# DMA transposes from SyncE in place of TensorE transposes of layer-norm outputs, in a one-layer encoder step

**Trace summary.** How to read it: one execution, slowest core, us unless ns; L and a number is a source line. 1 busy time by engine, 2 the same in 40 slices (tenths; PEclk the granted TensorE clock), 3 DMA queues, 4 the chain that set the end, 5 groups by cost and what they waited for, 6 DMA issues and landing times.

```text
span 5220.9 us, 87442 instructions; the slowest of 8 cores (5205.5 to 5220.9 us)
## 1 busy us (share of the span) xinstructions
PE 4988.6 (96%) x26064; PEld 2310.9 (44%) x26064; DVE 3118.8 (60%) x4857; ACT 1740.8 (33%) x3481; POOL 663.1 (13%) x1049
## 2 busy tenths in 40 slices
PE   6878899999999999999999999999999999999989
PEld 2334344444444444444444444444444444444434
DVE  2446456665665656656666566656656566665654
ACT  1234324233242423424344242332424234242421
POOL 1213002010110102001020010101101010010200
PEclk9899899999999999999999999999999999999999
DMA  9899655544544555444544545545455544545433
GB/s 173 162 224 226 164 195 146 185 152 144 182 145 166 156 183 157 140 159 139 196 151 148 183 124 172 172 148 182 142 170 150 182 158 140 183 144 178 129 131 101
DMA packets 299373, 845.99 MB, mean 162 GB/s; under 512 B 34896, under 2 KB 55696, under 8 KB 298928
## 3 DMA queue, kind: packets, MB, share of 16 engines
q1 hardware_dynamic: 255888, 755.72, 43.4%
q0 software_dynamic: 43040, 84.68, 10.7%
HBM read 847.93 MB, written 77.09 MB: 177 GB/s over the span
## 4 chain that ended last, share of the span: by engine, by line
PE 85%; DVE 6%; DMA 4%; issue 3%; ACT 1%; POOL 0%; another core or an unknown queue 0%; DVEq 0%; SPq 0%; ACTq 0%; POOLq 0%
PE ps_all L675 22%; PE ps_all L700 21%; PE ps_all L680 21%; PE ps_all L726 6%; PE ps_all L830 4%; PE ps_all L809 4%; DMA ringB<-w_big 3%; PE ps_all L778 1%; PE ps_all L714 1%; DVE h L1089 1%; PE ps_all L838 1%; DVE h L1091 1%; DMA small_bf<-ringS 1%; PE ps_all L790 1%; DVE h L1025 1%
## 5 line engine op out<-in xcount | busy, mean ns | idle before, releaser
L700 PE MATMUL ps_all<-ringB,hid 128*128 128x512 bf16 x5632 | 1266.2, 384 | 54.6 <-DMA ringB<-w_big 54.1
L700 PEld LDWEIGHTS ps_all<-ringB,hid 128*128 128x128 bf16 x5632 | 545.6, 99 | 721.5 <-issue 98.0
L1049 DVE SCALAR_TENSOR_TENSOR ft<-ft,ps_all 128x512 f32<-128x512 f32 x704 | 481.3, 684 | 561.9 <-ACT ft L862 559.8
L862 ACT ACTIVATE ft<-ps_all 128x512 f32<-128x512 f32 x704 | 420.4, 597 | 1098.3 <-PE ps_all L675 1096.4
L675 PE MATMUL ps_all<-xh,ringB 128*128 128x512 bf16 x2816 | 685.2, 387 | 31.5 <-DMA ringB<-w_big 31.5
L680 PE MATMUL ps_all<-hf,ringB 128*128 128x512 bf16 x2816 | 670.8, 381 | 19.8 <-DVE ft L1049 19.7
L675 PE MATMUL ps_all<-hf,ringB 128*128 128x512 bf16 x2816 | 679.0, 385 | 0.0
L680 PE MATMUL ps_all<-xh,ringB 128*128 128x512 bf16 x2816 | 667.2, 380 | 0.0
L1025 DVE SCALAR_TENSOR_TENSOR h<-h,ps_all 128x512 f32<-128x512 f32 x384 | 263.3, 686 | 633.3 <-PE ps_all L700 560.7
L1052 DVE TENSOR_TENSOR hid<-ft,ps_all 128x512 bf16<-128x512 f32 x704 | 483.9, 687 | 182.3 <-PE ps_all L680 138.9
L680 PEld LDWEIGHTS ps_all<-hf,ringB 128*128 128x128 bf16 x2816 | 275.3, 98 | 361.9 <-issue 41.2
(11 more groups left out here) (158 smaller groups left out, 4563.7 us busy)
## 6 DMA issues: line engine op xcount, KB each, us to landing
ringB<-big_bf SPq DMA_DIRECT2D x923, 512.0 KB, 4.0
ringS<-small_bf SPq DMA_DIRECT2D x512, 256.0 KB, 4.3
ringB<-w_big POOLq DMA_DIRECT2D x101, 512.0 KB, 19.5
h<-x SPq DMA_DIRECT2D x64, 512.0 KB, 5.4
big_bf<-ringB SPq DMA_DIRECT2D x64, 512.0 KB, 17.8
y<-h SPq DMA_DIRECT2D x64, 512.0 KB, 5.8
xh<-xt POOLq DMA_DIRECT2D x15, 1024.0 KB, 10.9
ringB<-big_bf SPq DMA_DIRECT2D x57, 256.0 KB, 4.6
```

Source lines behind the costliest of these rows:

```text
L700: op = pe.matmul(o, hd[:, f, s * 128:s * 128 + nt], big_slot(e)[:, (f % 4) * 512:(f % 4 + 1) * 512], start=f == 0, stop=f == NF - 1)
L862: act.activation(o, psum[i % NBANK_B][:, 0:width(t)], AF.Tanh, scale=0.5).then_inc(S["FUt"], 1)
L1049: dve.scalar_tensor_tensor(f, f, 1.0, go, ALU.add, ALU.mult).then_inc(S["evac"], 1)
```

**Old kernel.**

| quantity | value |
|---|---|
| time, median of 3 (lowest to highest) | 5234.76 us (5225.57 to 5715.53) |
| profiled execution, its own time | 5222.47 us |
| span of its slowest core | 5220.9 us (all cores 5205.5 to 5220.9) |
| mean granted TensorE clock, all cores | 0.980 to 0.982 |
| busy share of the span | TensorE 96%, VectorE 60%, ScalarE 33%, GpSimd 13% |
| chain that ended last | TensorE 85%, VectorE 6%, DMA 4%, issue 3%, ScalarE 1% |
| DMA | 845.99 MB, mean 162 GB/s; the queue of SyncE 43.4% of 16 engines' span, that of GpSimd 10.7% |

**Computes.**

```python
def _layer_norm(x, g, b):
    mu = jnp.mean(x, -1, keepdims=True)
    var = jnp.mean(jnp.square(x - mu), -1, keepdims=True)
    return (x - mu) * lax.rsqrt(var + LN_EPS) * g + b

def _swiglu(x, wg, wu, wd):
    return (jax.nn.silu(x @ wg) * (x @ wu)) @ wd

def _layer(x, p, ...):
    h = _layer_norm(ALPHA * x + 0.5 * _swiglu(x, ffn1_wg, ffn1_wu, ffn1_wd), ln1_g, ln1_b)
    z = h @ w_in                      # q, k, v, x_lru, gate_lru
    attn = windowed attention of q, k, v (chunks of 64, window 128, sinks, rotary)
    hs = rglru(causal_conv(x_lru))    # gates by sigmoid, linear scan over time
    lru = hs * gelu(gate_lru)
    mix = concatenate([attn, lru]) @ w_out
    h = _layer_norm(ALPHA * h + mix, ln2_g, ln2_b)
    h = _layer_norm(ALPHA * h + 0.5 * _swiglu(h, ffn2_wg, ffn2_wu, ffn2_wd), ln3_g, ln3_b)
    return h + sigmoid(h @ w_ple_gate) * (p @ w_ple)
```

**Change tried.** For all tiles but the last (SMP included), step T and step TC are replaced by one step TD: SyncE waits for the cast LNc and issues one DMA with transpose=True from lp into xh, hf or actS. It stands in SyncE's order at the place where T stood, after the weight load that the same slot's feed-forward step frees. Four copy buffers instead of two: the two new ones are the buffers gg of the LRU's gate branch, given out by the plan when the gate branch does not hold them. Casts and gate steps wait for the DMA that last read their buffer to have landed, and the projections wait for DMA semaphores instead of TC. X of cc 0 waits for all four subtiles of norm 0; V, K, Q, G and the other X follow it.

```diff
--- before.py
+++ after.py
@@ -77,6 +77,10 @@
         self.banks()
         self.rings()
 
+    def by_dma(self, t):
+
+        return t != self.ntiles - 1
+
     def up_slot(self, t, w, j):
         if w == 2:
             return PERIOD * (t + 1) + ((3 * j) // 2 if t == self.ntiles - 2 else j)
@@ -97,8 +101,11 @@
         p[u].append(("LNr", t, ln, s))
         p[u + 1].append(("LNn", t, ln, s))
         p[u + 2].append(("LNc", t, ln, s))
-        q[u + 2].append(("T", t, ln, s))
-        p[u + 3].append(("TC", t, ln, s))
+        if self.by_dma(t):
+            q[u + 2].append(("TD", t, ln, s))
+        else:
+            q[u + 2].append(("T", t, ln, s))
+            p[u + 3].append(("TC", t, ln, s))
 
     def ffn(self, t, w):
         ride = t == self.fat[w]
@@ -355,11 +362,44 @@
             seq += extra[i]
         self.seq = seq
 
+    def share_copies(self):
+
+
+        self.copy_in, self.copy_left, self.gate_left, self.gate_after = {}, {}, {}, {}
+        held = [None] * 4
+        when = [-1] * 4
+        gates = [0, 0]
+        busy = {}
+        soon = defaultdict(list)
+        for i, st in enumerate(self.seq):
+            if st[0] == "GGa":
+                soon[self.ordinal[st] % 2].append(i)
+        for i, st in enumerate(self.seq):
+            if st[0] == "GGa":
+                g = self.ordinal[st] % 2
+                busy[g] = True
+                self.gate_left[st] = held[2 + g]
+                held[2 + g] = None
+            elif st[0] == "GGd":
+                g = self.ordinal[st] % 2
+                busy[g] = False
+                gates[g] = self.n(*st)
+            elif st[0] == "LNc":
+                free = [0, 1] + [2 + g for g in (0, 1) if not busy.get(g) and
+                                 not any(0 < a - i < 60 for a in soon[g])]
+                b = min(free, key=lambda c: when[c])
+                self.copy_in[st] = b
+                self.copy_left[st] = held[b]
+                self.gate_after[st] = gates[b - 2] if b > 1 else 0
+                held[b] = st
+                when[b] = i
+
     def tables(self):
 
         self.down_parts, self.out_parts, self.ple_parts = {}, {}, {}
         self.sn_before, self.lnn_before = {}, {}
         self.up_before = {}
+        self.share_copies()
         down = out = ple = sn = up = 0
         lnn = defaultdict(int)
         open_half, open_norm = {}, {}
@@ -503,6 +543,7 @@
     ti = [sb("ti%d" % i, [128, TILE]) for i in range(2)]
     la = [sb("la%d" % i, [128, TILE]) for i in range(2)]
     gg = [sb("gg%d" % i, [128, TILE]) for i in range(2)]
+    lp += [g[:, :].bitcast(BF16) for g in gg]
     pT = sb("pT", [128, 2, TILE], BF16)
     pTs = sb("pTs", [128, 2, TS], BF16)
     ident = sb("ident_sb", [128, 128], BF16)
@@ -551,6 +592,8 @@
     d_wbig = [dsem("wbig%d" % i) for i in range(NB)]
     d_wsmall = [dsem("wsmall%d" % i) for i in range(NS)]
     d_h = [[dsem("h%d_%d" % (i, s)) for s in range(4)] for i in range(2)]
+    d_t = [[dsem("t%d_%d" % (i, s)) for s in range(4)] for i in range(3)]
+    d_tS = [dsem("tS%d" % i) for i in range(3)]
     d_hS, d_actS = dsem("hS"), dsem("actS")
     d_xt, d_xt1, d_pt, d_rope = dsem("xt"), dsem("xt1"), dsem("pt"), dsem("rope")
     d_setup, d_wbd, d_cache, d_state = dsem("setup"), dsem("wbd"), dsem("cache"), dsem("state")
@@ -625,6 +668,28 @@
                 cnt += 2
     h_final = {(i, s): 16 * 2 * len(range(i, ntiles, 2)) for i in range(2) for s in range(4)}
 
+    def norm_landed(q, t, ln, s):
+
+        if not plan.by_dma(t):
+            q.wait_ge(S["TC"], N("TC", t, ln, s))
+        elif t == SMP:
+            q.wait_ge(d_tS[ln], 16)
+        else:
+            q.wait_ge(d_t[ln][s], 16 * (t + 1))
+
+    def copy_free(q, held):
+
+        if held is not None:
+            _, t, ln, s = held
+            if plan.by_dma(t):
+                norm_landed(q, t, ln, s)
+            else:
+                q.wait_ge(S["T"], N("T", t, ln, s))
+
+    def all_landed(q, t, ln):
+        for s in range(1 if t == SMP else 4):
+            norm_landed(q, t, ln, s)
+
     n_setup = 6
 
     def pe_program(pe):
@@ -653,7 +718,7 @@
                 e = plan.big_of[(FAT[w] if t == SMP else t, w, "U", j)]
                 if j == 0:
                     if w == 2:
-                        pe.wait_ge(S["TC"], N("TC", t, 1, 0 if t == SMP else 3))
+                        all_landed(pe, t, 1)
                     elif t == SMP:
                         pe.wait_ge(d_actS, 16)
                     elif t == 1:
@@ -709,7 +774,7 @@
                 pe.wait_ge(S["LNc"], N("LNc", t, ln, s))
                 if plan.ordinal[st] == 0:
                     pe.wait_ge(d_ident, 16)
-                src = lp[plan.ordinal[("LNc", t, ln, s)] % 2]
+                src = lp[plan.copy_in[("LNc", t, ln, s)]]
                 for kk in range(8):
                     op = pe.transpose(psum_bf[b][:, kk * 128:kk * 128 + nt], src[0:nt, kk * 128:(kk + 1) * 128],
                                       ident[0:nt, 0:nt])
@@ -719,7 +784,8 @@
                 T = width(t)
                 e = plan.small_of[st]
                 small_ready(e)
-                pe.wait_ge(S["TC"], N("TC", t, 0, 0 if t == SMP else 3))
+                if st == ("X", t, 0):
+                    all_landed(pe, t, 0)
                 b, = take_bank(st)
                 a = act_of(t, 0)
                 for kk in range(8):
@@ -816,7 +881,7 @@
                 nt = rows(t)
                 end = s == 3 or t == SMP
                 bg, bp = take_bank(st)
-                pe.wait_ge(S["TC"], N("TC", t, 2, s))
+                norm_landed(pe, t, 2, s)
                 if t == SMP:
                     pe.wait_ge(d_ptS, 16)
                 else:
@@ -864,9 +929,10 @@
                 _, t, ln, s = st
                 n = plan.ordinal[st]
                 act.wait_ge(S["LNn"], N("LNn", t, ln, s))
-                if n >= 2:
-                    act.wait_ge(S["T"], n - 1)
-                act.copy(lp[n % 2][0:rows(t), :], h_rows(t, s)).then_inc(S["LNc"], 1)
+                copy_free(act, plan.copy_left[st])
+                if plan.gate_after[st] > 0:
+                    act.wait_ge(S["GGd"], plan.gate_after[st])
+                act.copy(lp[plan.copy_in[st]][0:rows(t), :], h_rows(t, s)).then_inc(S["LNc"], 1)
             elif k == "TC":
                 _, t, ln, s = st
                 nt = rows(t)
@@ -939,6 +1005,7 @@
                 act.wait_ge(S["G"], N("G", t, cc))
                 if n >= 2:
                     act.wait_ge(S["GGd"], n - 1)
+                copy_free(act, plan.gate_left[st])
                 act.activation(gg[n % 2][:, 0:T], psum[b][:, 0:T], AF.Square, scale=GELU_S).then_inc(S["GGa"], 1)
             elif k == "GGc":
                 _, t, cc = st
@@ -1405,6 +1472,13 @@
             k = st[0]
             if k == "LB" and not st[2]:
                 load_big(sp, st[1], False)
+            elif k == "TD":
+                _, t, ln, s = st
+                nt = rows(t)
+                sp.wait_ge(S["LNc"], N("LNc", t, ln, s))
+                sp.dma_start(out=act_of(t, ln)[:, :, s * 128:s * 128 + nt],
+                              in_=lp[plan.copy_in[("LNc", t, ln, s)]][0:nt, :], transpose=True
+                              ).then_inc(d_tS[ln] if t == SMP else d_t[ln][s], 16)
             elif k == "LS" and not st[2]:
                 load_small(sp, st[1], False)
             elif k == "WB":
```

**After the run.** The kernel now needs 0.51% more time.

| quantity | before | after |
|---|---|---|
| ratio of times, 95% interval | 1 | 1.0051 (1.0039 to 1.0062) |
| lowest time | 5225.57 us | 5253.26 us |
| span of the slowest core, profiled execution | 5220.9 us | 5251.7 us |
| mean granted TensorE clock, all cores | 0.980 to 0.982 | 0.974 to 0.977 |
| TensorE busy, idle (span less busy) | 4988.6, 232.3 us | 4936.6, 315.1 us |

The kernel is 0.5% slower. In some executions four or all eight cores are held at a lower clock; the ratios leave those out (the medians of all six executions, 5260.99 us after and 5281.98 us before, do not), and where a run has no others, the four cores at full clock are compared.

A forecast was written before the change was run, and what follows sets the result against it. TensorE, busy 96% of the span, was taken to bound the kernel: 5235 - 113 (transposes) - 5 (waits before them) + 45 (waits at X) + 5 (later weights, buffer waits) = 5167, rounded to 5165 us; 5110 to 5265 held 8 times in 10.

The forecast's parts named there:

- The two main terms: On TensorE: 113 us of transposes leave its queue, and 45 us of waits come back at X, reader of norm 0.
- 113 us of transposes leave TensorE: TensorE's queue: 183 groups of eight, 1464 pieces at 0.0774 us each, leave, 113 us.
- 45 us come back at the first reader of norm 0: Projection X: waits about 3 us for norm 0 in each of 15 tiles, 45 us.
- 5 to 9 us for the load ahead of it and the DMA together: SyncE's queue at norm 0: load and transpose together take 5 to 9 us, while X began 4.4 us later.
- the place in the queue: SyncE at norm 0: the new DMA is issued right behind a 512 KB weight load taking 4.0 us to land.
- the strongest rival: SyncE's queue: transposing DMA takes 10 us or more, X waits some 15 us per tile, 5372 us; slower by over 2%: 0.16.
- what leaves the busiest engine one for one: TensorE, busy 96% of the span: what leaves its queue shortens the span nearly one for one.
- five slots had been counted as enough: Norms 1 and 2: four or five slots, 14 us and more, should hide their DMAs.
- of which I had counted 5: TensorE's waits before the transposes, 32.1 us, belong partly to the last tile, which stays; 5 us counted as gain.
- The weights were hardly delayed: DMA queue: 48 MB extra beside 846 MB should fit; 5 us added for later weights and waiting casts and gates.

**Why the prediction was wrong.**

The prediction said 5165 us, 1.3% faster: 113 us of transposes leave TensorE, 45 us come back at the first reader of norm 0. Measured was 0.5% slower. The two main terms had the right sign, but the gain was sized too large and the cost too small, and two costs were put at nothing: the clock behind a wait, and freed time that other waits take back.

**Main cause of the measured outcome.** The DMA of the last subtile of norm 0 lands after TensorE has reached the first projection that reads it. TensorE waits there 64.0 us in all, in 15 waits, and behind ten of them it runs on at the lower clock for some microseconds, which lost 21 us more. In one case a wait of 3.07 us was followed by sixteen matmuls almost wholly at 1.2 GHz, eight of them in 3.57 us instead of 1.89 us. With each DMA issued ahead of the weight loads of its slot, and nothing else changed, the wait outside the first tile fell from 41.5 to 12.9 us and the kernel went from 0.5% slower to 0.26% faster than before (ratio 0.9974, 0.9962 to 0.9986). With that norm alone back on TensorE it was 0.56% faster (0.9944, 0.9925 to 0.9964). So the other two norms by DMA are a gain, and this one turns it into a loss.

**What leaves TensorE: 113 us said, 82 us found.** The prediction divided the busy time of the transposes (120.8 us) by their number: 77 ns each. But busy time counts the tail of the last transpose of a group, which overlaps the next matmul. The timeline of before has it: a group that started at 2985.66 is 0.61 us long, and the next matmul started at 2986.10, 0.44 us later; over the 186 stretches of transposes in the trace the median from the start to the start of the next matmul is 0.447 us. So 183 groups are 183 x 0.447 = 82 us. The Trainium skill, "TensorE: Matmul & The Clock Gate", section "Back-to-back issue gap", gives about 56 ns from matmul to matmul at 128 columns as an isolated gap and about 81 ns in a stream with weight loads; here it is 0.447 / 8 = 56 ns with a weight load for each, so this case agrees with the first and the second does not hold in it.

**Waits at norm 0: 45 us said, 64 us found.** Outside the first tile the size came out, 14 waits of 3.0 us with 3 us said, but partly by luck. The prediction gave the DMA 4.4 us until its reader was due and 5 to 9 us for the load ahead of it and the DMA together. In the tile looked at, SyncE issued the DMA at 1420.97, after waiting for the matmuls that free the slot of the load ahead, and TensorE was ready for the reader at 1423.5: 2.6 us and not 4.4 were left. The DMA landed 5.4 us after its issue, near the short end of the estimate, and the two misses cancelled. The first tile waited 22.5 us, as its DMAs queue among the first weights while the DMA engines are nearly full (0.9 in the first slices); the prediction counted it like the others.

The mechanism, the place in the queue, was right. In that tile six weight loads were issued from 1404.8 to 1409.2 us, then one load between every two transposes; all landed one behind the other, the last load at 1425.37 and the last transpose at 1426.36, and the reader started at 1426.60. That the transposing itself is slow, the strongest rival, is out as the cause of the wait: with plain DMAs of the same bytes, which leave the norms untransposed, the wait on the four cores compared was 58.1 to 60.6 us instead of 64.0 to 69.7, and landing took 6.1 us instead of 5.7. The Trainium skill says the same in "Advanced Engine Details and Errata", section "X-Bar Transpose (TRN2)" ("TRN2 transpose DMAs are as fast as regular DMAs"). This case agrees for the landing of 256 KB in a loaded queue. It does not for the issue by SyncE, which took at least 1.2 us against 0.60 us, and the kernel with plain DMAs was 12 to 19 us shorter on these cores, so the transposing form has a share of its own in the loss.

**The clock: missing.** The prediction priced a wait at its length. The granted clock fell from 0.980 to 0.974 on the slowest core. As the lower level is half the full one, that is 2 x (1 - 0.980) x 5220.9 = 209 us at 1.2 GHz before and 2 x (1 - 0.974) x 5251.7 = 273 us after. Only what falls on running matmuls costs anything: 147 us of it before and 196 us after, 49 us more. Half of that, 25 us, is lost; the stretches behind the waits at norm 0 alone lost 21 us, by the starts of their matmuls.

**The freed time is not all used: missing.** The prediction took what leaves the busiest engine one for one. In slots where VectorE makes norm 0, ft, the gate factor of the feed-forward that VectorE also makes, then comes late: waits of 0.33 and 0.50 us where a transpose of 0.45 us had stood. Over the kernel the waits on ft rose from 19.7 to 32.6 us (from 11 to 35 times) and those on the softmax's Pn from 53.8 to 68.1 us. With norm 0 on TensorE the waits on ft were back at 10 times and 21.3 us. One wait of 9.6 us on norm 1 came too, between 400 and 450 us, where the DMA engines are full, in a place where five slots had been counted as enough. With norm 0 on TensorE, and so without any late DMA there, 122 groups went (54 us) and about 29 us came.

**The sum**, on the slowest cores: -82 us of transposes, +83 us of idle time (232.3 to 315.1 us) and +25 us of half clock make +26 us; the spans differ by 30.8 us, and 5 us stay unexplained. In the idle time are +64 at norm 0, +14 on Pn, +13 on ft, +10 on norm 1, and -22 at the transposes themselves (32.1 to 10.3 us), of which I had counted 5.

**What was right.** The weights were hardly delayed: 4.3 us to landing against 4.0 us, and 79.2 us of waits for the first loads against 85.6. The 183 DMAs raised the share of SyncE's queue from 43.4% to 49.9%.

**Still open.** How much the shorter issue of a plain DMA is worth, and how much of the wait of tile 0 could be had back: with the early issue and that norm 0 on TensorE, the ratio was 0.9964 (0.9949 to 0.9978) against 0.9974 (0.9962 to 0.9986) with the early issue alone, which the intervals do not separate. Early issue of norms 1 and 2 with norm 0 on TensorE was not run. Reading norm 0 one slot later is no way out in this plan: it took the waits on the DMA down to 24.4 us, but the waits on ft went up to 87.1 us and the ratio was 1.0128; the same shift without any DMA made the fastest execution 1.5% slower.

**What to carry to other kernels.**

Price what leaves a pipelined engine from start to start in the timeline, never by busy time over count, and look at what it had been covering. Before a step moves to a DMA queue, read what stands ahead of it there, and what the issuing engine itself waits for: here the order of the DMA and the weight loads of its slot decided between loss and gain. And a wait of some microseconds on TensorE can cost more than its length, since the matmuls behind it can run at half clock; move the steps whose readers are far away, and leave the one whose reader is next.

**What the runs showed of the hardware.**

A wait of 3.07 us was followed by sixteen matmuls almost wholly at 1.2 GHz (3.57 and 3.20 us for eight, granted clock 0.53 in the stretch); one of 0.56 us at the same place of the plan was followed by matmuls at 1.89 us for eight. The length of the wait alone did not decide it: among the waits at norm 0 the clock fell behind one of 2.12 us (0.73 over the next 6.4 us) and not behind one of 3.11 us (1.00). A transposing DMA of 128x1024 bf16 from SBUF to SBUF held SyncE at least 1.2 us to issue, 3.4 and 3.9 us behind a burst of six weight loads, and 18 us once in tile 0, where a plain one in 256-byte pieces took 0.60 us in the median and 2.8 us at most. In the tile looked at, each of the four transposing DMAs landed 0.8 to 1.2 us after the weight load issued just ahead of it.
